# A decoder layer on one core: later first taps, z split by blocks, w_out by merged blocks, weights in fetch order

### What is the reference?

```python
mod = jax.nn.silu(c) @ w_ada + b_ada
sh1, sc1, gt1, sh2, sc2, gt2 = jnp.split(mod[:, None, :], 6, axis=-1)
hm = rmsnorm(x, g_mix) * (1.0 + sc1) + sh1
proj = hm @ w_in + b_in
u_lru, gate_lru, conf_a, conf_b, bg_lru, bg_conf = jnp.split(proj, SPLITS, axis=-1)
xc, new_lru_buf = causal_dwconv(u_lru, lru_buf, lru_conv_w, lru_conv_b)
hseq, h_last = rg_lru(xc, h0, start, lru_wa, lru_ba, lru_wx, lru_bx, lru_lambda)
out_a = (hseq * jax.nn.gelu(gate_lru)) @ w_lru_o
glu = conf_a * jax.nn.sigmoid(conf_b)
dc, new_conf_buf = causal_dwconv(glu, conf_buf, conf_conv_w, conf_conv_b)   # 31 taps
out_b = jax.nn.silu(layernorm(dc, conf_ln_g, conf_ln_b)) @ w_conf_o
merged = jax.nn.sigmoid(bg_lru) * out_a + jax.nn.sigmoid(bg_conf) * out_b
x = x + gt1 * (merged @ w_out)
hf = rmsnorm(x, g_ffn) * (1.0 + sc2) + sh2
x = x + gt2 * moe(hf, w_router, b_router, w_gate, w_up, w_down)
```

### What was edited?

Four things. The first taps of the last block (7) come after chunk 24 instead of 22. `z_hi` and `z_lo` are made in eight blocks instead of two halves, and VectorE makes the first four blocks of `z_lo` before the last recurrence step (`lru_4(1)`) instead of after it. The first tile of the `w_out` product runs over blocks 0 to 6 of `merged` as they come, for both halves, and then over block 7. The host lays out `w_in`, `w_conf_o`, `w_lru_o`, `w_out` and the first two parts of `w_ada` so that each load reads one contiguous run for each partition (a column piece of 256 took eight runs of 1 KB for each partition).

```diff
-                sp.dma_start(raw[n % 2], source[kind][0].rearrange("(k p) n -> p k n", p=P)
-                             [:, :, g * GW + c * HW:g * GW + (c + 1) * HW]).then_inc(raw_full[n % 2], 16)
+                sp.dma_start(raw[n % 2], source[kind][2 * g + c].rearrange("p (k n) -> p k n", k=KC)).then_inc(raw_full[n % 2], 16)
...
-                    sp.dma_start(ada_w[b][h], a["w_ada"][0].rearrange("(k p) n -> p k n", p=P)
-                                 [:, :, h * D + 2 * b * P:h * D + 2 * (b + 1) * P]).then_inc(ada_in[b], 16)
+                    sp.dma_start(ada_w[b][h], a["ada_strips"][4 * h + b].rearrange("p (k n) -> p k n", k=KC)).then_inc(ada_in[b], 16)
...
-            taps_after = {6: 1, 8: 2, 10: 3, 13: 4, 17: 5, 20: 6, 22: 7}
+            taps_after = {6: 1, 8: 2, 10: 3, 13: 4, 17: 5, 20: 6, 24: 7}
...
-                    for h in range(2):
-                        act.wait_ge(z_ok, h + 1)
-                        hs = slice(h * GC, (h + 1) * GC)
-                        s_.activation(z_hi[:, hs], z[:, hs], ACT.Copy).then_inc(z_hi_ok, 1)
+                    for k in range(KC):
+                        act.wait_ge(z_ok, k // GC + 1)
+                        s_.activation(z_hi[:, k, :], z[:, k, :], ACT.Copy).then_inc(z_hi_ok, 1)
...
-                    if x_hi is z_hi and k % GC == 0:
-                        pe.wait_ge(z_lo_ok, k // GC + 1)
+                    if x_hi is z_hi:
+                        pe.wait_ge(z_lo_ok, k + 1)
...
-            drained(pe, len(work) - 1)
             drained(pe, len(work) - 2)
-            pe.wait_ge(merged_ok, KC)
+            assert bank(len(work) - 2) == 0
...
+            def w_out_first():
+
+                for h in range(2):
+                    pe.wait_ge(wo_full[h], 16)
+                    for k in range(KC - 1):
+                        pe.wait_ge(merged_ok, k + 1)
+                        mm(ps[:, h, :], merged[:, k, 0:P], wo[h][:, k, :], start=(k == 0), stop=False)
+                drained(pe, len(work) - 1)
+                pe.wait_ge(merged_ok, KC)
+                for h in range(2):
+                    mm(ps[:, h, :], merged[:, KC - 1, 0:P], wo[h][:, KC - 1, :], start=False, stop=True).then_inc(out_ps, 1)
...
+            def z_second(k):
+
+                dve.wait_ge(z_hi_ok, k + 1)
+                v.tensor_tensor(z_lo[:, k, :], z[:, k, :], z_hi[:, k, :].bitcast(F32), ALU.subtract).then_inc(z_lo_ok, 1)
+
+            for k in range(GC):
+                z_second(k)
             lru_4(1)
-
-            for h in range(2):
-                dve.wait_ge(z_hi_ok, h + 1)
-                hs = slice(h * GC, (h + 1) * GC)
-                v.tensor_tensor(z_lo[:, hs], z[:, hs], z_hi[:, hs].bitcast(F32), ALU.subtract).then_inc(z_lo_ok, 1)
+            for k in range(GC, KC):
+                z_second(k)
...
+    def column_pieces(w, n):
+        w = _np.reshape(w, (KC, P, -1, n))
+        return w.transpose(2, 1, 0, 3).reshape(-1, P, KC * n)
+
+    feed("pieces_in", column_pieces(inputs["w_in"], GW // 2))
```

More of the change, by code:

```diff
@@ L393, in build @@
         y_out = [sem(f"y_out{s}") for s in range(2)]
-        def cols(w, g):
-            return w[0].rearrange("(k p) n -> p k n", p=P)[:, :, g * GW:(g + 1) * GW]
-        source = {"in": a["w_in"], "co": a["w_conf_o"], "lo": a["w_lru_o"]}
+        source = {"in": a["pieces_in"], "co": a["pieces_co"], "lo": a["pieces_lo"]}
         piece_of = {key_n: n for n, key_n in enumerate(stream)}
@@ L627, in _ @@
             spread(sh2_bc, 3, bc_in)
-            sp.wait_ge(z_lo_ok, 2)
-            sp.dma_start(wo[0], cols(a["w_out"], 0)).then_inc(wo_full[0], 16)
+            sp.wait_ge(z_lo_ok, KC)
+            sp.dma_start(wo[0], a["halves_out"][0].rearrange("p (k n) -> p k n", k=KC)).then_inc(wo_full[0], 16)
             sp.wait_ge(w_lo_ok, len(split_at))
-            sp.dma_start(wo[1], cols(a["w_out"], 1)).then_inc(wo_full[1], 16)
+            sp.dma_start(wo[1], a["halves_out"][1].rearrange("p (k n) -> p k n", k=KC)).then_inc(wo_full[1], 16)
             sp.wait_ge(pairs, place[("in", G_BL + 1, GC - 1)] + 1)
@@ L1359, in w_out_samples @@
                 ins.then_inc(out_ps, 2)
+            def w_out_first():
[8 more added lines that the diff above has]
+                    mm(ps[:, h, :], merged[:, KC - 1, 0:P], wo[h][:, KC - 1, :], start=False, stop=True).then_inc(out_ps, 1)
             def w_out(t):
+                if t == 0:
+                    w_out_first()
+                    return
                 if t == NT - 1:
@@ L2171 @@
          'lru_ba', 'lru_bx', 'lru_lambda', 'g_mix', 'lru_conv_b', 'b_in']
-_INS = ['x_prompt', 'x_sample', 'state_conf_conv', 'w_ada', 'b_ada', 'g_ffn', 'w_in', 'lru_wa', 'lru_wx', 'w_lru_o', 'w_conf_o', 'w_out', 'w_router', 'b_router', 'w_gate', 'w_up', 'w_down', 'g_final']
+_INS = ['x_prompt', 'x_sample', 'state_conf_conv', 'w_ada', 'b_ada', 'g_ffn', 'lru_wa', 'lru_wx', 'w_router', 'b_router', 'w_gate', 'w_up', 'w_down', 'g_final']
 _OUTS = [('yp', (1, 512, 1024)), ('ys', (8, 4, 1024)), ('hp', (1, 1, 1024)), ('lcp', (1, 1, 3, 1024)),
@@ L2200 @@
     feed("conv_states", _np.pad(states, ((0, 0), (0, 0), (0, 0), (0, TS))).reshape(P, KC * NS * (W30 + TS)))
+    def column_pieces(w, n):
+        w = _np.reshape(w, (KC, P, -1, n))
+        return w.transpose(2, 1, 0, 3).reshape(-1, P, KC * n)
+    feed("pieces_in", column_pieces(inputs["w_in"], GW // 2))
+    feed("pieces_co", column_pieces(inputs["w_conf_o"], GW // 2))
+    feed("pieces_lo", column_pieces(inputs["w_lru_o"], GW // 2))
+    feed("halves_out", column_pieces(inputs["w_out"], GW))
+    feed("ada_strips", column_pieces(inputs["w_ada"][:, :, 0:2 * D], 2 * P))
     build(nc, aps)
```

### Where does the old version spend its time?

The page is one execution under the profiler, slowest core; times in us unless marked ns, Lnnn a source line. Parts: engine busy times, 40 slices in busy tenths (PEclk is TensorE's granted clock), DMA queues, the critical chain, the costliest instruction groups (busy, mean ns, idle before and its releaser), DMA issues.

```text
span 946.1 us, 12923 instructions
## 1 busy us (share of the span) xinstructions
PE 858.2 (91%) x5297; PEld 717.7 (76%) x5297; DVE 706.7 (75%) x943; ACT 415.0 (44%) x379; POOL 302.9 (32%) x177
## 2 busy tenths in 40 slices
PE   3899999989999999989999983799999999999973
PEld 3798888989988797889994553688887777787841
DVE  2429999999794996982024477789989988898837
ACT  5443232322256223341201213567777767787623
POOL 5344565726600110242311141113232443241010
PEclk9999999999999999999999995799999999999987
DMA  9978668312120140332446123689999999999932
GB/s 320 334 227 290 229 232 287 123 46 90 65 69 2 45 134 1 121 117 90 161 154 248 45 102 144 222 285 353 376 378 325 348 339 347 341 358 339 329 107 95
DMA packets 76536, 194.38 MB, mean 205 GB/s; under 512 B 7972, under 2 KB 49060, under 8 KB 66093
## 3 DMA queue, kind: packets, MB, share of 16 engines
q1 hardware_dynamic: 71245, 182.19, 54.4%
q0 software_dynamic: 5088, 10.99, 4.3%
q10 hardware_dynamic: 144, 0.38, 0.1%
HBM read 185.41 MB, written 16.47 MB: 213 GB/s over the span
## 4 chain that ended last, share of the span: by engine, by line
PE 37%; DVE 35%; DMA 16%; ACT 6%; issue 3%; SPq 2%; POOL 1%; POOLq 0%; DVEq 0%; ACTq 0%
PE ps L1284 18%; DVE ps L1675 13%; DMA ring_a<-in_w_up 10%; DVE slot_c L1843 8%; PE ps L1272 6%; PE ps L1372 6%; DMA ring_a<-in_w_gate 3%; ACT slot_c L1080 2%; DVE slot_a L1843 2%; PE ps L1458 2%; SPq L538 2%; PE ps L1316 1%; DMA region_b<-in_w_ada 1%; DVE region_b L1979 1%; PE ps L1237 1%
## 5 line engine op out<-in xcount | busy, mean ns | idle before, releaser
L756 POOL TENSOR_TENSOR w_lo<-ring_a,w_hi 128x2048 fp32r<-128x2048 f32 x28 | 130.3, 4655 | 257.0 <-ACT w_hi L941 256.9
L1843 DVE TENSOR_TENSOR slot_c<-ring_a,slot_c 128x2048 fp32r<-128x2048 f32 x72 | 163.7, 2287 | 25.7 <-ACT slot_c L1080 25.4
L1284 PE MATMUL ps<-hm_hi,w_hi 128*128 128x272 f32 x720 | 152.2, 293 | 6.6 <-ACT region_c L980 4.0
L1080 ACT ACTIVATE slot_c<-ring_a 128x2048 fp32r<-128x2048 f32 x72 | 137.1, 1916 | 46.2 <-DMA ring_a<-in_w_gate 28.3
L1284 PE MATMUL ps<-hm_hi,w_lo 128*128 128x272 f32 x720 | 148.9, 289 | 0.0
L1284 PE MATMUL ps<-hm_lo,w_hi 128*128 128x272 f32 x720 | 148.9, 289 | 0.0
L1675 DVE SCALAR_TENSOR_TENSOR ps<-region_b,rt,ps 128x512 f32<-128x512 f32 x208 | 137.6, 743 | 0.0
L1458 PE MATMUL ps<-slot_c,xgt_hi 128*128 128x512 f32 x384 | 127.0, 400 | 4.2 <-DVE slot_c L1843 3.0
L1284 PEld LDWEIGHTS ps<-hm_hi,w_hi 128*128 128x128 f32 x720 | 112.9, 190 | 21.9 <-issue 18.4
L1284 PEld LDWEIGHTS ps<-hm_lo,w_hi 128*128 128x128 f32 x720 | 113.5, 189 | 0.0
L1284 PEld LDWEIGHTS ps<-hm_hi,w_lo 128*128 128x128 f32 x720 | 113.1, 190 | 0.0
(11 more groups left out here) (331 smaller groups left out, 1417.0 us busy)
## 6 DMA issues: line engine op xcount, KB each, us to landing
ring_a<-in_w_gate SPq DMA_DIRECT2D x32, 1024.0 KB, 8.1
ring_a<-in_w_up SPq DMA_DIRECT2D x32, 1024.0 KB, 8.5
ring_a<-in_w_down SPq DMA_DIRECT2D x32, 1024.0 KB, 7.4
ring_a<-in_w_in SPq DMA_DIRECT2D x24, 1024.0 KB, 6.2
region_c<-in_w_ada SPq DMA_DIRECT2D x20, 1024.0 KB, 5.7
ring_a<-in_w_conf_o SPq DMA_DIRECT2D x4, 1024.0 KB, 6.6
ring_a<-in_w_lru_o SPq DMA_DIRECT2D x4, 1024.0 KB, 5.2
region_d<-in_w_ada SPq DMA_DIRECT2D x3, 1024.0 KB, 13.3
```

The costliest lines, as they stand in the source:

```text
L756: g.tensor_tensor(w_lo[:, q % 2], raw[split_at[q] % 2], w_hi[:, q % 2].bitcast(F32), ALU.subtract)\
L1080: s_.activation(hi_slot(n), raw_slot(n), ACT.Copy).then_inc(unit_hi, 1)
L1284: ins = mm(ps[:, bank(n) + h, 0:HALF], w[:, q % 2, k, m * P:(m + 1) * P], x[:, k, h * HALF:(h + 1) * HALF], start=(k == 0 and w is w_hi an ...
L1843: v.tensor_tensor(lo_slot(n), raw_slot(n), hi_slot(n).bitcast(F32), ALU.subtract).then_inc(unit_lo, 1)
```

### How long did it take before?

| what | value |
|---|---|
| median of three runs | 942.92 us (937.68 to 947.82) |
| profiled execution | 948.0 us, span 946.1 us |
| TensorE (PE) busy | 858.2 us, 91% |
| VectorE (DVE) busy | 706.7 us, 75% |
| ScalarE (ACT) busy | 415.0 us, 44% |
| GpSimd (POOL) busy | 302.9 us, 32% |
| DMA, mean | 205 GB/s |
| the chain that ended last | PE 37%, DVE 35%, DMA 16%, ACT 6% |

### What happened to the run time?

The edit cost 0.52% of the run time.

The changed kernel took 948.32 us (median of 20 runs, 945.16 to 953.05) against 943.0 us for the kernel before (20 runs, 937.68 to 948.83). The ratio is 1.0052, with a 95% interval of 1.0033 to 1.0070: slower by half a per cent, about 4.9 us. The profiled execution has a span of 949.7 us (946.1 before).

What follows compares the result with a forecast made beforehand. No single engine was taken as the limit, but a chain of waits through first weight loads, VectorE's convolution, then TensorE. Terms -1.6 - 3.5 + 2.4 - 1.7 = -4.4 us took 942.9 to about 938.5 us, range 931 to 945.

Steps and rivals of the forecast that it cites:

- The first loads: First weight loads: faster landing gives back TensorE's 1.59 us stall for a `w_ada` strip, -1.6 us; later loads off the path.
- The later taps: End of the convolution: without TensorE's 3.97 us stall at 210 us the mean's subtraction starts about 4 us earlier, counted -3.5.
- z by blocks: Before the last recurrence step: four low parts of z delay the PSUM pair TensorE awaits at 420 us, +2.4 us.
- the sentence on the other side: Whole kernel, strongest opposite case: loads no sooner, mean unmoved, z order costing 2.4 us plus TensorE's colder start; about 945 us.
- `w_out` by blocks: `w_out` product: 14 matmuls fill TensorE's 1.78 us idle at 496.5 us for the last merged block, -1.7 us.

### Why was the prediction wrong?

The forecast was 938.5 us, 4.4 us faster; the kernel took 948.3 us, 4.9 us slower at a ratio of 1.0052.

**Main cause.** Two parts of the change made the kernel slower than before. The larger is VectorE's new order: four low parts of z run ahead of the last recurrence step, on the path on which TensorE waits for z. With only those four operations put back behind that step (z's order undone) the kernel took 943.81 us, a ratio of 0.9981 (0.9958 to 1.0005) instead of 1.0052, so this order costs about as much as the whole loss. Second are the later taps, the last block's first taps after chunk 24 instead of 22: with only these back after chunk 22 it took 944.87 us, a ratio of 1.0009 (0.9983 to 1.0035). The two intervals overlap, so these times do not rank the two. The traces do, with one trace for each kernel: the stretch from the first matmul for the convolution's variance to the end of the first product with z is 5.26 us longer with the new order (160.24 against 154.98), and the stretch from the start of the convolution to that matmul is 3.30 us longer with the late taps (205.12 against 201.82). With both undone, so that only the layout and the `w_out` product are new, the kernel took 941.5 us, a ratio of 0.9957.

The forecast missed most on the taps: -3.5 us forecast, about +3.3 measured. For z it had the sign and too small a size.

**The first loads: right.** The forecast gave them the 1.59 us that TensorE waited for a strip. The convolution began 1.64 us earlier (68.28 us instead of 69.92). It did not pass on in full: with layout and `w_out` alone the variance came only 0.99 us earlier (270.01 instead of 271.00). Nor did every trace with the new layout have it: in the one with z's order undone TensorE ran its first products at 1.2 GHz after 2.59 us of idle, and the convolution began at 69.81 us.

**The later taps: wrong in sign.** The forecast was -3.5 us. The step that failed: VectorE's last block was to end where it did (251.3 us), and 2.5 us (an estimate) behind it the mean was to be subtracted, 4 us earlier than before. Instead the block ended at 253.26 us, the sum, its matmul and its copy took 4.40 us, and the subtraction began at 257.66 us, 0.19 us earlier than before. Removing TensorE's stall of 3.97 us had let ScalarE and GpSimd run ahead. GpSimd's products then fell on the start of VectorE's blocks 6 and 7, where VectorE's operations read two tensors from SBUF: four of them took 1.17 to 1.20 us instead of 0.75. A small operation ahead of block 7 met a GpSimd weight split and took 1.09 instead of 0.24. That is 0.45 + 0.43 + 0.42 + 0.42 + 0.85 = 2.57 us, and with the taps alone undone the convolution ended 2.61 us sooner. Operations that read one tensor from PSUM did not change (26 of them in 17.21 us in either case).
The Trainium skill, "SBUF — State Buffer", section "Who interferes with whom", says that a VectorE instruction with two SBUF inputs contends with a GpSimd instruction that reads SBUF, and one with at most one does not outside the two-port modes. By that rule the opening operations suffer and the other 26 do not, and the trace agrees (1.17 against 0.75 us, and 17.21 us unchanged).

The idle time itself only moved, and so did the path. TensorE ran through to 247 us, then stood 7.40 us for the convolution's sum. In the kernel before, the variance waited for the subtraction of the mean; now it waits for TensorE's next product, which waits for a GpSimd weight split that comes behind the sum (254.63 us, 252.73 before). That product started at 259.19 us instead of 257.36, and its 96 matmuls took 14.21 us, the first of them at 1.2 GHz, where 48 pairs at the 0.25 us from start to start of the higher clock make 12.0. So moving the stall gave no gain: the variance began at 273.4 us, against 270.08 us with the old taps.

**z by blocks: right mechanism, too small.** The forecast was +2.4 us, from four of eight blocks of 4.75 us. VectorE's four took 2.53 us (414.70 to 417.23), as counted. Left out was what follows. TensorE's idle ahead of z grew from 2.64 to 5.47 us, and behind it TensorE ran longer at 1.2 GHz: its first product with z took 8.80 us, against 7.62 us in the kernel before and 6.09 us with the order undone. ScalarE's four separate copies (the high parts) of the second half took 2.29 us, where one took 2.02. From the variance to the end of that product the change needs 160.24 us; the kernel before needs 156.79 and the order undone 154.98. So the term is +3.5 us against before and +5.3 us against the same kernel without it, where the forecast had 2.4. The 5.3 are 2.55 us of a later start and 2.71 us of a slower product. The two figures differ mainly by luck of the clock: the kernel before ran a part of this product at 1.2 GHz too, after 2.64 us of idle, and the kernel with the order undone ran it at 2.4 GHz after 2.93. The risk was named in the sentence on the other side (a colder start), with 945 us, but not counted.

**`w_out` by blocks: right.** Forecast -1.7 us; from the end of the first z product to the first expert matmul the change takes 166.97 us, the kernel before 168.99: -2.0 us.

With the measured terms the sum at the first expert matmul is +2.40 (first loads and taps together, at the variance) + 3.45 - 2.02 = +3.83 us: 600.61 instead of 596.78. The rest up to the 4.9 us of the device times lies within their interval (3.1 to 6.6 us, from 1.0033 and 1.0070).

### What carries over to other kernels?

Ask of work that is put ahead of a step who waits for that step; here four operations of 0.63 us went ahead of the one on which TensorE waited, and TensorE's longer idle cost once more through its clock. Taking away a wait on one engine moves the work of all that follow it in order: look where the freed engine will wait next (here for the convolution's sum), and which operations on a shared path will then meet. A change in four parts should be read in four parts: layout and `w_out` alone give 941.5 us, 0.43% faster than the kernel before beside it, and the two other parts hide that. Not all of the 0.43% need be theirs: in its trace 1.8 of the 4.8 us gained by the first expert matmul lie in the product with z, which ran at 2.4 GHz there and in part at 1.2 GHz in the kernel before.

### What did the runs show of the hardware that was not expected?

A GpSimd split of 128x2048 held up the VectorE operations with two SBUF tensors that met it in the recurrence until it was over, a small one as long as a large one. In the kernel before, one split met a scan of 512 elements (5.56 us) and the next an operation on 32 elements (4.57 us, where its like takes 0.22); in the changed kernel both met scans, and four scans took 13.32 us instead of 8.93. The summary of that line of the changed kernel, for its eight scans (nanoseconds: shortest, median, longest):

```profile
L1741 DVE TENSOR_TENSOR_SCAN region_d<-region_b x8: 1194/1212/5581, 335.1 to 409.2; 128x512 f32<-128x512 f32 x8
```

So this delay did not vanish; it went to another operation. It was not z's order that moved it: with layout and `w_out` alone, where that order is the old one, four scans took 13.31 us, and from the first of them to the end of the recurrence step both that kernel and the kernel before needed 17.8 us.

The layout raised what the DMA engines moved in the first loads. Busy times by stretch, the kernel before and then after (the last columns are the granted clock, the DMA share and GB/s):

```profile
20.00:34.00 14.00, 10.92 (x204) 9.86 (x207) 8.26 (x20) 6.23 (x9) 5.46 (x3) 1.00 1.10 348
```

```profile
20.00:34.00 14.00, 12.49 (x245) 11.38 (x244) 8.52 (x21) 6.24 (x9) 5.48 (x3) 1.00 1.01 420
```

With one run of 8 KB for each partition they moved 420 GB/s there (421 with layout and `w_out` alone), with eight runs of 1 KB 348 GB/s. The 1 MB strip for which TensorE had waited held the issuing queue for 0.43 us instead of 2.92. The run length alone does not make the 2.92: the first 1 MB weight load of the kernel before, with the same short runs, held the queue for 0.43 us too.

Ahead of z, TensorE came out of nearly the same idle time at either clock: after 2.64 us in the kernel before at 1.2 GHz (0.66 us a pair), after 2.65 us (layout and `w_out` alone new) and 2.93 us (the four operations back behind the recurrence step) at 2.4 GHz (a whole product in 6.07 and 6.09 us). After 5.47 to 6.58 us it was at 1.2 GHz in all three kernels with z's new order.
